# The last 512 KB piece of an MoE weight stream, loaded as sixteen transfers of eight partitions each

## The diff under test

The final piece (the fourth of the last chunk of expert 31) is issued as sixteen transfers. Each has eight of the 128 partitions and the same 4 KB of each, 32 KB in all. All sixteen raise the semaphore that the one transfer raised, so the waits on it count 15 transfers more; the same holds for the count of the loop that handles overfull experts.

```diff
+LAST_SLICES = 16
...
             count = sum(slot_of(g) == b for g in range(N_MIX)) + sum(n % NBUF == b for n in range(k + 1)
                                                                      if b % 2 == 0 or not in_pair(n))
+            if is_item(m, NE - 1) and c == CPE - 1:
+                count += LAST_SLICES - 1
...
+            if b == expert_buffer(NE - 1, CPE - 1):
+                last += LAST_SLICES - 1
             return 16 * (last + 1) + 16 * i
...
                 for q in range(count):
                     cols = slice(q * SLOTW // count, (q + 1) * SLOTW // count)
                     done = pieces[q] if q < count - 1 else full[b]
-                    sp.dma_start(buffers[b][:, cols], src[:, cols]).then_inc(done, 16)
+                    if is_item(m, NE - 1) and c == CPE - 1 and q == count - 1:
+                        for i in range(LAST_SLICES):
+                            rows = slice(i * P // LAST_SLICES, (i + 1) * P // LAST_SLICES)
+                            sp.dma_start(buffers[b][rows, cols], src[rows, cols]).then_inc(done, 16)
+                    else:
+                        sp.dma_start(buffers[b][:, cols], src[:, cols]).then_inc(done, 16)
```

## The computation

```python
def expert_block(args):                       # one block of tokens of one expert e
    tok, gate, e = args
    xb = xf[tok]
    hh = xb @ w_gu[e] + b_gu[e]               # w_gate_up: 1024 x 2048 per expert
    g_h = jnp.minimum(hh[:, :D_FF], SWIGLU_LIMIT)
    u_h = jnp.clip(hh[:, D_FF:], -SWIGLU_LIMIT, SWIGLU_LIMIT)
    act = (u_h + 1.0) * (g_h * jax.nn.sigmoid(SWIGLU_ALPHA * g_h))
    out = act @ w_dn[e] + b_dn[e]             # w_down: 1024 x 1024 per expert
    return out * gate.astype(out.dtype)[:, None]
...
x = x + _moe(...)
return _rms_norm(x, norm_final_w)
```

## The kernel as it stood

| | |
|---|---|
| Time, median of 3 | 1170.78 us (1170.61 to 1170.85) |
| The profiled execution: its own time | 1173.36 us |
| Its span in the trace | 1171.5 us |
| Mean granted TensorE clock | 0.997 of full speed |
| TensorE busy (matmuls) | 1116.8 us, 95% of the span |
| The main DMA queue | 440.77 MB, 90.1% of 16 engines |
| DMA rate over the span | 377 GB/s of HBM reads |

### Its profile

How to read it: one execution, slowest core, us unless ns; L and a number is a source line. 1 busy time by engine, 2 the same in 40 slices (tenths; PEclk the granted TensorE clock), 3 DMA queues, 4 the chain that set the end, 5 groups by cost and what they waited for, 6 DMA issues and landing times.

```text
span 1171.5 us, 13741 instructions
## 1 busy us (share of the span) xinstructions
PE 1116.8 (95%) x5753; PEld 561.3 (48%) x5753; DVE 341.7 (29%) x623; ACT 258.1 (22%) x406; POOL 37.5 (3%) x88
## 2 busy tenths in 40 slices
PE   9999999999999999999999999999999999999997
PEld 8999888874333334433343333433333333333332
DVE  5887566751112122221221112212122121221112
ACT  6673457621111111111111111111111111111002
POOL 2013300000000000000000000000000000000000
PEclk9999999999999999999999999999999999999999
DMA  7744437879999999999999999999999999999996
GB/s 259 289 148 146 147 140 278 331 294 379 426 429 429 427 428 434 429 430 430 430 428 433 432 430 431 430 430 430 430 431 430 431 434 430 431 431 429 425 423 248
DMA packets 43827, 442.67 MB, mean 378 GB/s; under 512 B 6269, under 2 KB 8649, under 8 KB 24586
## 3 DMA queue, kind: packets, MB, share of 16 engines
q1 hardware_dynamic: 43322, 440.77, 90.1%
q0 software_dynamic: 464, 1.31, 0.4%
HBM read 441.02 MB, written 1.05 MB: 377 GB/s over the span
## 4 chain that ended last, share of the span: by engine, by line
PE 67%; DMA 30%; ACT 1%; DVE 1%; issue 0%; SPq 0%; DVEq 0%; ACTq 0%
PE bank L1741 36%; DMA ring<-in_w_gate_up_dram 17%; DMA xyqk<-in_w_gate_up_dram 6%; PE bank L1401 5%; PE bank L1402 5%; PE bank L1403 5%; PE bank L1734 4%; PE bank L1843 4%; DMA ring<-in_w_down_dram 3%; DMA spare_vz<-in_w_gate_up_dram 3%; ACT conv L861 1%; PE bank L1805 1%; PE bank L1746 1%; DMA ring<-in_w_in_dram 1%; PE bank L1799 1%; PE bank L1685 1%
## 5 line engine op out<-in xcount | busy, mean ns | idle before, releaser
L1741 PE MATMUL bank<-ring,conv 128*64 128x512 f32 x1248 | 279.5, 596 | 11.5 <-ACT conv L861 8.8
L1267 DVE TENSOR_SCALAR conv<-bank 128x512 f32<-128x512 f32 x32 | 22.1, 692 | 673.6 <-PE bank L1741 673.5
L1741 PEld LDWEIGHTS bank<-ring,conv 128*64 128x64 f32 x1248 | 86.6, 137 | 182.3 <-issue 167.8
L1741 PE MATMUL bank<-ring,au 128*64 128x512 f32 x608 | 134.4, 594 | 11.8 <-DMA ring<-in_w_gate_up_dram 11.8
L853 ACT ACTIVATE conv<-conv 128x512 f32<-128x512 f32 x32 | 20.2, 630 | 460.6 <-DVE conv L1267 460.6
L1401 PE MATMUL bank<-ringr 128*128 128x256 f32 (+1 forms) x304 | 96.9, 319 | 0.0
L1741 PE MATMUL bank<-spare_vz,conv 128*64 128x512 f32 x416 | 93.6, 596 | 2.7 <-ACT conv L861 2.7
L1741 PEld LDWEIGHTS bank<-ring,au 128*64 128x64 f32 x608 | 42.7, 137 | 100.3 <-issue 80.0
L1741 PE MATMUL bank<-xyqk,conv 128*64 128x512 f32 x384 | 86.2, 596 | 3.2 <-ACT conv L861 2.7
L865 ACT ACTIVATE conv<-bank 128x512 f32<-128x512 f32 x31 | 18.5, 597 | 219.6 <-PE bank L1741 219.6
L1734 PE MATMUL bank<-x,xp 128*128 128x128 f32 x544 | 65.6, 275 | 0.0
(11 more groups left out here) (332 smaller groups left out, 1136.3 us busy)
## 6 DMA issues: line engine op xcount, KB each, us to landing
ring<-in_w_gate_up_dram SPq DMA_DIRECT2D x26, 4096.0 KB, 38.8
ring<-in_w_down_dram SPq DMA_DIRECT2D x36, 2048.0 KB, 38.8
ring<-in_w_gate_up_dram SPq DMA_DIRECT2D x26, 2048.0 KB, 15.0
spare_vz<-in_w_gate_up_dram SPq DMA_DIRECT2D x9, 4096.0 KB, 38.8
xyqk<-in_w_gate_up_dram SPq DMA_DIRECT2D x9, 4096.0 KB, 37.1
ring<-in_w_in_dram SPq DMA_DIRECT2D x12, 2048.0 KB, 8.6
xyqk<-in_w_down_dram SPq DMA_DIRECT2D x12, 2048.0 KB, 37.7
spare_vz<-in_w_down_dram SPq DMA_DIRECT2D x12, 2048.0 KB, 38.4
```

The source lines that it names most:

```text
L1267: V.tensor_scalar(gmin, hg[:, :], LIMIT, None, ALU.min).then_inc(s_g, 1)
L1741: ins = mm(bank[hf * SL:(hf + 1) * SL, :], lhsT[hf], rhs[hf], start=start, stop=stop)
```

## Expected

The prediction put the kernel's end on the edge between weight stream and TensorE. Double bytes (1.2 us) and completions (0.7 us) made +1.9 us, or about +0.5 in the other case; +1.3 between gave 1172.1 us, range 1170.7 to 1174.4.

## Timing with the edit

About level: a run takes 0.33% more time than it did.

The kernel became slower by 0.33%: 1174.90 us (median of six runs, 1173.96 to 1176.21) against 1170.78 us, a ratio of 1.0033 with a 95% interval of 1.0022 to 1.0043. That is 4.1 us, where 1.3 us were forecast, and above the range's upper end of 1174.4.

What follows compares the result with a forecast made beforehand.

Steps and rivals of the forecast that it cites:

- The last piece has no slack, so that a delay counts one for one.: At TensorE's last 24 matmuls: the final w_down piece arrives just in time; any delay moves the end equally, earlier gains nothing.
- Eight partitions are spread over eight engines, which carry 64 KB each: +1.2 us.: Final piece's DMA: always the same eight engines carry 64 KB instead of 32 KB, 1.2 us more at 27 GB/s.
- The average over two cases: End of the weight stream: +1.9 us if the latest engine is among the eight, about +0.5 otherwise; between them +1.3 us.
- The second case: Latest engine among the other eight: those lose their 32 KB, the earlier eight end near 1158.5 plus 1.9; end moves about +0.5 us.
- Sixteen completions at 0.05 us each: +0.7 us.: On the eight engines: sixteen transfers bring sixteen completions, guessed at 0.05 us each, 0.7 us more.
- 27 GB/s per engine: Tail of the weight stream: its rate falls in steps of about 27 GB/s, one engine each; 32 KB takes 1.2 us.
- the sum: End of the kernel: 1.2 us for double bytes and 0.7 us for completions, +1.9 us, weighed against +0.5 to give +1.3 us.
- Issuing costs nothing.: SyncE: 0.29 to 0.58 us per small transfer, so fifteen more end by about 1149, well ahead of 1155; no cost.
- The strongest way to a slower end: Eight engines' queues: each small completion holds its queue some 0.3 us, 4.8 us plus 1.2 us more, giving 1176.8 us.

## Review

### Why the prediction was wrong

The forecast was 1172.1 us, "within 0.2%", with 1170.7 to 1174.4 as the range; measured were 1174.9 us, slower by 0.33%.

**The main cause.** Cut into transfers of eight partitions, the last piece is carried by eight of the sixteen DMA engines, and while it moves the packets become slow: a 4 KB packet takes 0.26 us instead of 0.16. The stretch of time in which the last chunk's packets move (here called the tail) grew from 9.79 to 12.18 us, by 2.4 us. Two costs follow at its end. TensorE's last row starts 0.9 us later behind the last packet, because the semaphore increments land late, and 1.4 us are lost because TensorE's clock had fallen in the wait. From the first packet of the tail to the end of the span these make 4.7 us between the two profiles; the medians are 4.1 us apart.

**"The last piece has no slack, so that a delay counts one for one."** Right, and slightly too mild. In a second profile of the kernel before, TensorE already waited about 0.33 us in its last 24 matmuls.

**"Eight partitions are spread over eight engines, which carry 64 KB each: +1.2 us."** Right that eight engines carry it: 113 more packets under 512 B fit sixteen transfers of eight completions, and 128 increments landed on the semaphore as the data came in. The size is near. Two single transfers of all 128 partitions, both with their source rows dealt out otherwise than in the plain one, had a tail of 12.25 us on eight engines and of 11.23 us on sixteen, a difference of 1.0 us.

**The average over two cases, "+1.9 if the latest engine is among the eight, +0.5 if not: +1.3".** Wrong. The second case rests on the other engines ending near 1158.5 us. But the rate of the kernel before was already down to 218 GB/s, eight engines by the prediction's own reading, at about 1156 us; by that the eight that had ended would come to about 1157.9 us with 1.9 us more, and the case would have given nothing. The measured tail alone grew by 2.4 us, more than either case.

**"Sixteen completions at 0.05 us each: +0.7 us."** The size was near, the place wrong. They don't hold up the data: at the end of the changed kernel's stream one engine sends a 4 KB packet and its completion every 0.161 us, against some 0.156 us for packets alone in the kernel before. What they delay is the signal. There the completions are written every 0.161 us, but the increments land on the semaphore 0.203 us apart, so that each comes later behind its packet than the one before. The last one landed 1.39 us after the end of the last packet, against 0.48 us with a single transfer, and in every kernel that waited for it TensorE's last row started 0.04 to 0.05 us after it. That is the 0.9 us of the hand-over (1.43 us against 0.53 from the last packet to that row). With eight transfers of sixteen partitions, which leave each engine eight completions instead of sixteen, the hand-over was 1.00 us. Why increments land no closer is not shown.

**The step that failed: a packet's time was taken as fixed, 27 GB/s per engine.** It did not stay so: in the three microseconds from the fifth to the eighth of the tail a 4 KB packet took 0.26 to 0.27 us instead of 0.16. With one transfer on all sixteen engines, the same bytes for each, but its source written as sixteen groups of rows, the tail grew by 1.44 us, 149 of 512 packets were over 0.2 us, and the kernel took 1.9 us more. So of the 2.4 us by which the tail grew with the change some 1.0 us are the double bytes and some 1.4 us the slow packets (an estimate from these two single transfers). Cutting into eight transfers of sixteen partitions, which keeps all engines at work, still made 133 packets slow and cost 1.3 us. That the source rows of a transfer are neighbours is not the reason: reading every fourth row and writing neighbouring partitions left the tail at 12.21 us. The reverse, neighbouring rows written to every fourth partition, shortened it to 11.62 us; 109 packets were slow instead of 198, but these took 0.31 us, about twice 0.16. This points to the SBUF side as the place where engines meet, but only a part of the slow packets went away, so the place is argued and not shown. The Trainium skill, page "SBUF — State Buffer", section "Door 1: The DMA port swizzle", says that SBUF has sixteen ports for DMA, that four neighbouring partitions share one, and that bandwidth follows the number of ports reached. By that, the plain transfer leaves each engine a port of its own and each of the changed forms puts several engines on one. The trace agrees in sign, and with the target spread in a factor of two; in the change itself the factor was 1.6. Which engine wrote which partition is not in it, so this stays an inference.

**Left out of the sum: the clock.** After a wait of 2.26 us TensorE's granted clock was 0.50, its 1.2 GHz level, and the matmuls behind it took 1.51 instead of 1.08 us and 3.78 instead of 1.99 us. From the start of the last row to the first read by ScalarE, 4.48 us passed instead of 3.11: 1.4 us. The three other ways of cutting the piece into sixteen transfers waited 2.23 to 2.26 us before the last row; in them the clock fell later, and it cost 0.95 us. In none of the kernels that waited 1.41 us or less there did it fall before the final norm. This is why one transfer on eight engines, with nearly the same tail, 12.25 us, took 1173.1 us and not 1174.9: it had neither the longer hand-over nor the low clock.

**"Issuing costs nothing."** Right. The sixteen issues took 10.7 us and were over at 1146.1 us, while the slow stretch began near 1152 us.

**The strongest way to a slower end, "completions hold the queue: 1176.8 us".** The side was right, the mechanism wrong: the queue sent packet and completion every 0.161 us, and only the increments landed later, by 0.9 us at the end and not by 4.8.

### What to carry to other kernels

Don't cut a transfer by partitions and expect it to land sooner: here each way of doing so cost 1.3 to 4.1 us. The other pieces of this stream are cut along the free dimension, all 128 partitions in each. When a DMA change is costed, look at GB/s together with the busy share: 236 GB/s at a share of 1.01 were slow packets on sixteen busy engines, 242 GB/s at a share of 0.62 were engines that are done. Count the completions on each engine too: many short ones in a row make the last increment late. And at the end of a kernel price a wait on TensorE twice, once for its length and once for what the lower clock does to the products behind it.

### What the runs showed of the hardware

- A completion in a stream of 4 KB packets is all but free for the data: 0.161 us from packet to packet with one completion each, some 0.156 us without.
- The semaphore increments of the last engine landed 0.203 us apart in all five kernels that cut the piece, though the completions were written every 0.161 us. With eight completions for each of sixteen engines the last increment landed 0.95 us after the last packet's end, with sixteen for each of eight 1.23 to 1.39 us, and with a single transfer 0.48 us.
- When the last 512 KB were dealt out otherwise than as one plain 128-partition transfer, packets became slow: 109 to 205 of 512 took over 0.2 us, with a median of 0.25 to 0.31 us instead of 0.16, also where the bytes per engine were unchanged. Pieces that the change had not touched landed later too (TensorE waited 0.45 and 0.33 us for them).
- After waits of 2.23 to 2.26 us before its last row TensorE's granted clock fell to 0.50 ahead of the final norm, in four kernels of four.
